# A decoder trunk in float32: the output gate's projection in pieces inside the doubling of the triangular solve, and the fine levels of the doubling on packed 32-column blocks

**Profile.** How to read it: one execution, slowest core, us unless ns; L and a number is a source line. 1 busy time by engine, 2 the same in 40 slices (tenths; PEclk the granted TensorE clock), 3 DMA queues, 4 the chain that set the end, 5 groups by cost and what they waited for, 6 DMA issues and landing times. The chain is left out here.

```text
span 2409.7 us, 46754 instructions
## 1 busy us (share of the span) xinstructions
PE 2094.8 (87%) x16154; PEld 1674.7 (69%) x16154; DVE 1529.1 (63%) x2561; ACT 1137.0 (47%) x1829; POOL 381.9 (16%) x364
## 2 busy tenths in 40 slices
PE   5989979899879899798998599956999999999950
PEld 4877868778758778687787388845777777666630
DVE  5674655746566646557366366775777776766657
ACT  5444534544354445345343323313666665555546
POOL 0201102011002021020110000002333332222200
PEclk9989979899789799798897799977999999999975
DMA  3101101011111011010110454425999999999969
GB/s 111 44 28 45 36 20 53 28 36 45 44 64 36 28 45 36 19 54 21 38 42 15 165 166 141 146 105 234 360 367 362 361 369 365 354 353 352 343 228 369
DMA packets 96444, 362.85 MB, mean 151 GB/s; under 512 B 18480, under 2 KB 34992, under 8 KB 71728
## 3 DMA queue, kind: packets, MB, share of 16 engines
q1 hardware_dynamic: 68656, 293.59, 33.7%
q0 software_dynamic: 20736, 41.99, 4.5%
q10 hardware_dynamic: 6912, 25.17, 2.6%
HBM read 327.12 MB, written 67.11 MB: 164 GB/s over the span
## 5 line engine op out<-in xcount | busy, mean ns | idle before, releaser
L907 PE MATMUL ps<-hT_hi,W_hi 128*128 128x512 f32 x1024 | 420.0, 410 | 15.4 <-issue 15.4
L909 PE MATMUL ps<-hT_hi,W_lo 128*128 128x512 f32 x1024 | 404.3, 395 | 1.1 <-issue 1.1
L908 PE MATMUL ps<-hT_lo,W_hi 128*128 128x512 f32 x1024 | 403.7, 394 | 0.0
L1792 DVE TENSOR_TENSOR e_w_lo<-e_wgu,e_w_hi 128x1024 fp32r<-128x1024 f32 x192 | 230.3, 1222 | 139.0 <-ACT e_w_hi L1738 130.8
L1738 ACT ACTIVATE e_w_hi<-e_wgu 128x1024 fp32r<-128x1024 f32 x192 | 198.0, 1056 | 188.0 <-DMA e_wgu<-in_w_up 101.7
L1855 PE MATMUL e_gu<-e_w_hi,e_x_hi 128*128 128x512 f32 x512 | 226.8, 443 | 10.2 <-DVE e_x_lo L1799 10.2
L907 PEld LDWEIGHTS ps<-hT_hi,W_hi 128*128 128x128 f32 x1024 | 196.2, 192 | 54.8 <-issue 20.4
L909 PEld LDWEIGHTS ps<-hT_hi,W_lo 128*128 128x128 f32 x1024 | 195.0, 190 | 44.5 <-issue 2.7
L908 PEld LDWEIGHTS ps<-hT_lo,W_hi 128*128 128x128 f32 x1024 | 196.0, 191 | 34.2
L1857 PE MATMUL e_gu<-e_w_hi,e_x_lo 128*128 128x512 f32 x512 | 201.4, 393 | 0.0
L1856 PE MATMUL e_gu<-e_w_lo,e_x_hi 128*128 128x512 f32 x512 | 200.6, 392 | 0.0
(11 more groups left out here) (366 smaller groups left out, 4272.3 us busy)
## 6 DMA issues: line engine op xcount, KB each, us to landing
e_wgu<-in_w_gate SPq DMA_DIRECT2D x48, 1024.0 KB, 9.4
e_wgu<-in_w_up SPq DMA_DIRECT2D x48, 1024.0 KB, 20.5
e_wd<-in_w_down SPq DMA_DIRECT2D x48, 1024.0 KB, 15.3
W<-in_w_proj SPq DMA_DIRECT2D x65, 512.0 KB, 3.7
k_wgu<-in_w_gate SPq DMA_DIRECT2D x16, 1024.0 KB, 9.0
k_wgu<-in_w_up SPq DMA_DIRECT2D x16, 1024.0 KB, 19.9
k_wd<-in_w_down SPq DMA_DIRECT2D x16, 1024.0 KB, 14.7
c_y<-tmp_y SPq DMA_DIRECT2D x16, 1024.0 KB, 15.5
```

Of the source, the lines that this page charges most:

```text
L907: mm(out, l_hi, r_hi, start=(k == 0), stop=False)
L908: mm(out, l_hi, r_lo, start=False, stop=False)
L909: return mm(out, l_lo, r_hi, start=False, stop=(k == KD - 1))
L1792: V.tensor_tensor(by_gate(part_of(w_lo, q)), raw_part(i, q), by_gate(part_of(w_hi, q)).bitcast(F32), ALU.subtract).then_inc(E["wlo"], 1)
```

**Starting point.**

| | before |
|---|---|
| median of 3 runs | 2413.75 us |
| profiled execution, own time | 2411.33 us |
| span of its profile | 2409.7 us |
| TensorE (PE) busy | 2094.8 us, 87% |
| PE weight loads (overlap PE) | 1674.7 us, 69% |
| VectorE (DVE) busy | 1529.1 us, 63% |
| ScalarE (ACT) busy | 1137.0 us, 47% |
| GpSimd (POOL) busy | 381.9 us, 16% |
| mean granted clock of TensorE | 0.91 of full |

**Computes.**

```python
def layer(h):
    proj = rmsnorm(h) @ w_in
    hq, hf, hi, hg, gqkv, gz, ga, gb = split(proj)      # each head: 128 columns of hq, hf, hi, hg, gq, gk, gv, gz
    o_hg = hgrn2_mixer(hq, hf, hi, lower_bounds)
    o_hg = o_hg * rsqrt(mean(o_hg**2) + eps) * w * silu(hg)     # hg is the output gate, "Z" in the kernel
    gq, gk, gv = silu(causal_conv(gqkv))                # 4 taps; then q and k are l2-normalised
    ...

def gated_deltanet_mixer(q, k, v, a, b_logit):          # by chunks; gc = cumsum of log decay, bc = beta
    dec = where(incl, exp(gc_t - gc_s), 0)
    a_mat = where(strict, bc * (kc @ kc.T) * dec, 0)
    rhs = concat([kc * (bc * exp(gc)), vc * bc])
    w_c, u_c = triangular_solve(I + a_mat, rhs)         # unit lower triangular
    qk = (qc @ kc.T) * dec
    def step(state, ...):
        v_new = u_n - w_n @ state
        o = qg_n @ state + qk_n @ v_new
        state = gend_n * state + kdec_n.T @ v_new
```

**Modification.** Of the eight projections of a head, that of the output gate (Z) moves from third place to seventh. It is done in eight parts of six products each, called inside `solve`: after the first products of levels 0 to 2 and after the second products of levels 0 to 4. The projections behind it move forward by one place, and the orders of the other jobs on TensorE, ScalarE and VectorE follow. For levels 0 to 4 the diagonal 32x32 blocks of a chunk are kept side by side in 32 columns (XK, YK, PK), so that merges, copies and transposes handle 128 columns of a group where they handled 512; before level 4's result is stored, the packed blocks are spread into a zeroed X_ by a mask.

```diff
+WEIGHT_ORDER = (0, 1, 3, 4, 5, 6, 2, 7)
...
-    jobs = pair("F", "Q", "Z") + level(0) + level(1) + pair("VF") + level(2) + level(3) + pair("V")
-    jobs += pair("Gq", "KL", "AF", "DS", "Gk", "GR")
-    jobs += [(("OH", g), 6 + g) for g in range(NG)] + [(("Gv", 0), None)]
-    jobs += pair("NH", "KT") + [(("Gv", 1), 7)] + pair("KK")
-    jobs += [(("QK", g), 6 + g) for g in range(NG)]
+    jobs = pair("F", "Q", "VF") + level(0) + level(1) + pair("Gq") + level(2) + level(3) + pair("V")
+    jobs += pair("Gk", "KL", "GR", "AF", "DS") + [(("Gv", 0), None)] + pair("KT", "KK", "QK")
+    jobs += [(("OH", g), 6 + g) for g in range(NG)] + [(("Gv", 1), None)] + pair("NH")
+    jobs += [(("Z", g), 6 + g) for g in range(NG)]
...
+        XK, YK = (Y_[:, i * NC * BLK:(i + 1) * NC * BLK].rearrange("p (c i) -> p c i", i=BLK) for i in range(2))
+        PK = PP[:, 0:NC * BLK].rearrange("p (c i) -> p c i", i=BLK)
...
+                            if l < 5:
+                                t.done(A(PK[:, g * CPG:(g + 1) * CPG], bank_at[("P", l, g)][:, 0:CPG * BLK]
+                                         .rearrange("p (c i) -> p c i", i=BLK), ACT.Copy), "P")
+                            else:
+                                t.done(A(gs(PP, g), bank_at[("P", l, g)][:], ACT.Copy), "P")
...
                     split(3)
                     decays(1)
                     t.wait("cum", 1)
-                    project_out("Z", "thZ", H["lf"], ACT.Tanh, scale=0.5)
+                    project_out("VF", "vf", H["lf"])
                     decays(2)
                     split(4)
                     decays(3)
...
                     t.wait("D", 6)
                     t.wait("qhat", 2)
                     t.done(A(H["kl"][:], H["d1"][:], ACT.Exp, scale=-1.0), "EL")
-                    t.wait("zh", 2)
-                    project_out("VF", "vf", H["lf"])
+                    project_out("Gq", "rawq", raw["q"], off=HALO)
+                    first_tap(0)
                     split(5)
                     project_out("V", "v", H["v"])
-                    project_out("Gq", "rawq", raw["q"], off=HALO)
-                    first_tap(0)
-                    project_out("KL", "klt", KLT)
-                    split(6)
                     t.wait("conv", 3)
                     t.done(A(tmp["q"], conv["q"], ACT.Tanh, scale=0.5), "thc")
                     project_out("Gk", "rawk", raw["k"], off=HALO)
                     first_tap(1)
+                    project_out("KL", "klt", KLT)
                     project_out("GR", "egr", EGR, ACT.Exp)
-                    split(7)
+                    split(6)
...
+                    split(7)
                     for l in range(4):
                         solve_out(l)
                     t.wait("conv", 9)
                     t.done(A(tmp["v"], conv["v"], ACT.Tanh, scale=0.5), "thc")
                     solve_out(4)
-                    split(8)
+                    project_out("Z", "thZ", H["lf"], ACT.Tanh, scale=0.5)
                     solve_out(5)
                     project_out("WT", "nw", NW, scale=-1.0)
+                    split(8)
                     t.wait("kw", 3)
+                    t.wait("zh", 2)
                     for c in range(NC):
                         t.wait("pVN", c + 1)
                         t.done(A(VN[:, c % 2, :], bank_at[("VN", c)][:, 0:P], ACT.Copy, scale=KN[:, K_W, c:c + 1]), "vn")
...
                         h = SOLVE_LEVELS[l + 1]
                         for g in range(NG):
-                            if l < 5:
+                            if l < 4:
                                 t.wait("pX", 2 * l + g + 1)
                                 t.hold()
-                                t.done(merge(V, X_, g, l + 1, False, half_data(bank_at[("X", l, g)][:], h, False)), "X")
-                                if l < 4:
-                                    t.wait("X", 2 * l + g + 1)
-                                    t.done(V.transpose(gs(Y_, g), gs(X_, g)), "yt")
+                                pairs = lambda ap: ap.rearrange("p c (b w) -> p c b w", w=2 * h)[:, :, :, 0:h]
+                                mk = msk[:, M_CMP + 16 * l:M_CMP + 16 * (l + 1)].rearrange("p (b w) -> p b w", w=h)
+                                t.done(V.copy_predicated(
+                                    pairs(XK[:, g * CPG:(g + 1) * CPG]), mk.unsqueeze(1).to_broadcast([P, CPG, 16 // h, h]),
+                                    pairs(bank_at[("X", l, g)][:, 0:CPG * BLK].rearrange("p (c i) -> p c i", i=BLK))), "X")
+                                t.wait("X", 2 * l + g + 1)
+                                t.done(V.transpose(YK[:, g * CPG:(g + 1) * CPG].rearrange("p c i -> p (c i)"),
+                                                   XK[:, g * CPG:(g + 1) * CPG].rearrange("p c i -> p (c i)")), "yt")
+                            elif l == 4:
+                                if g == 0:
+                                    t.wait("xz", 1)
+                                    for q in range(NG):
+                                        t.hold()
+                                        mk = msk[:, M_BLK:M_BLK + P].rearrange("p (b i) -> p b i", i=BLK).unsqueeze(1)
+                                        t.done(V.copy_predicated(
+                                            gs(X_, q).rearrange("p (c b i) -> p c b i", c=CPG, i=BLK),
+                                            mk.to_broadcast([P, CPG, P // BLK, BLK]),
+                                            XK[:, q * CPG:(q + 1) * CPG].unsqueeze(2)
+                                            .to_broadcast([P, CPG, P // BLK, BLK])), "xd")
+                                t.wait("pX", 2 * l + g + 1)
+                                t.wait("xd", g + 1)
+                                for b in (0, 64):
+                                    last = V.tensor_copy(
+                                        c4(gs(X_, g))[b + 32:b + 64, :, b:b + 32],
+                                        bank_at[("X", l, g)][b + 32:b + 64, 0:CPG * BLK].rearrange("p (c i) -> p c i", i=BLK))
+                                t.done(last, "X")
...
+                    conv_silu(0)
+                    for j in range(1, TAPS):
+                        conv_tap(1, j)
+                    for g in range(NG):
+                        t.wait("egr", g + 1)
+                        t.done(V.tensor_tensor(c4(gs(DM, g)), c4(bank_at[("GR", g)][:]), per_chunk(GC[:, KGC], g),
+                                               ALU.subtract), "dm")
                     for g in range(NG):
                         t.wait("pA", 9 + g)
                         t.wait("att", 7 + g)
...
+                    conv_silu(1)
...
                     split(6)
-                    conv_silu(0)
-                    for j in range(1, TAPS):
-                        conv_tap(1, j)
-                    for g in range(NG):
-                        t.wait("egr", g + 1)
-                        t.done(V.tensor_tensor(c4(gs(DM, g)), c4(bank_at[("GR", g)][:]), per_chunk(GC[:, KGC], g),
-                                               ALU.subtract), "dm")
-                    conv_silu(1)
-                    split(7)
-                    for g in range(NG):
-                        t.done(V.tensor_copy(c4(gs(Y_, g)), over_chunks(ident)), "eye")
+                    t.done(V.tensor_copy(YK, cst[:, C_UNIT:C_UNIT + BLK].unsqueeze(1).to_broadcast([P, NC, BLK])), "eye")
...
                         t.done(last, "at")
-                        t.wait("eye", g + 1)
-                        t.wait("at", g + 1)
+                    for g in range(NG):
+                        t.wait("pQK", g + 1)
+                        t.done(V.tensor_tensor(gs(QKD, g), bank_at[("QK", g)][:], gs(DECT, g), ALU.mult), "qkd")
+                    t.wait("eye", 1)
+                    t.wait("at", NG)
+                    for b in range(0, P, BLK):
                         t.hold()
-                        t.done(merge(V, Y_, g, 0, True, half_data(gs(AT_, g), 1, True)), "xy")
-                        t.wait("xy", g + 1)
-                        t.done(V.transpose(gs(X_, g), gs(Y_, g)), "yt")
-                    for l in range(6):
+                        mk = msk[b:b + BLK, M_SOLT + b // 2:M_SOLT + b // 2 + BLK // 2].unsqueeze(1)
+                        last = V.copy_predicated(YK[b:b + BLK, :, 1:BLK:2], mk.to_broadcast([BLK, NC, BLK // 2]),
+                                                 c4(AT_[:])[b:b + BLK, :, b + 1:b + BLK:2])
+                    t.done(last, "xy")
+                    t.wait("xy", 1)
+                    t.done(V.transpose(XK.rearrange("p c i -> p (c i)"), YK.rearrange("p c i -> p (c i)")), "yt")
+                    t.done(V.memset(X_[:], 0.0), "xz")
+                    for l in range(5):
                         solve_merge(l)
                         if l < 3:
                             conv_tap(2, l + 1)
                         if l == 3:
                             conv_silu(2)
```

(125 more changed lines are left out.)

6 lines of the change are left out of this document (removed).

**Outcome.** The edit saved 2.7% of the run time.

| | before | after |
|---|---|---|
| median | 2412.86 us (4 runs) | 2350.12 us (2344.04 to 2352.62, 4 runs) |
| ratio to before | | 0.9734, 95% interval 0.9701 to 0.9767 |
| profiled execution, own time | 2411.33 us | 2349.77 us |
| span of its profile | 2409.7 us | 2348.2 us |
| TensorE busy | 2094.8 us | 2055.5 us |

The kernel is 2.7% faster, some 62 us. Three stretches of the second head follow: the first two lie in its doubling, the third in the stage behind it (level 5 and the scan). Columns as in the earlier trace rows: PE, PEld, DVE, ACT, POOL busy with counts, then the granted clock.

A forecast was written before the change was run, and what follows sets the result against it. In the doubling TensorE was held short of work, waiting on ScalarE and VectorE, with its clock at 0.50. 7.6 + 3.3 + 1 - 3.5 = 8.4 us per head, times 8, took 2414 to 2347, rounded to 2350 us; range 2325 to 2395.

The forecast's parts named there:

- main step: In the doubling: one projection moved in as eight pieces, each longer than the wait it stands behind; 7.6 us per head vanish.
- Idle time of 7.6 us per head: TensorE's idle time at the doubling's two L981 groups, 53.2 us over seven heads, expected to vanish behind the pieces.
- The charge of 3.5 us per head for new waits: Deducted for gate's tanh before the last level's copies, a weight split inside the scan, and both groups' joined doubling start.
- That the pieces hold the clock in the doubling: In the doubling: dense pieces hold the clock at 1.00, so 576 small products cost 3.3 us less per head.
- The 14 ns forecast for after: In the doubling: cost of one small product at clock 1.00, giving 8.1 us for a head's 576.
- the 11.4 us per head put for before: In the doubling before the change: a head's 576 small products, at 19 ns each and clock 0.50.
- the other way that the prediction named: In the doubling: clock still 0.50, pieces cost 19 us more per head, about 2505 us; slower by over 0.5%: 0.09.
- That what follows the doubling gains 1 us: Behind the doubling, into the scan: about 1 us per head gained if the pieces hold the clock at 1.00.
- That a projection costs 19 us per head: The moved projection: 48 products of about 0.395 us, 19 us per head, in eight pieces of 2.4 us.
- The forecast of 8.4 us per head: Whole head: net gain of 7.6 + 3.3 + 1 - 3.5 us, times 8 heads, 67 us.

**Why the prediction was right.**

The prediction gave 2350 us and 2350.12 us were measured. Its main step holds, and the exact number is partly luck: several terms were off and cancelled.

The main cause. With the output gate's projection taken out of the doubling and done in one go ahead of it, the kernel took 2406.2 us; with the pieces inside but the doubling on full chunks it took 2355.3 us. So the pieces carry the gain. Every one of these kernels has the new order of the other work: with it the ratio to the kernel before is 0.9732 with the pieces alone, 0.9734 with pieces and packing, 0.9936 with packing alone and 0.9915 with neither. Of the 2.7%, about 0.85% (some 20 us) is thus the new order and about 1.8% (some 40 to 45 us) the pieces. The packed columns are worth nothing measurable here.

Idle time of 7.6 us per head, waits on copies and merges, would vanish: less than half of it did. All eight heads had 61.1 us ahead of the small products before and 36.5 us after. Of the 61.1 us, about 15 us were not waits on copies or merges but stops that no engine released. The old waits are nearly gone, but a new one of 3.8 us per head stands at the doubling's start, where ScalarE still has a norm, a table load, a copy, a tap and a weight split to do before level 0's copies.

The charge of 3.5 us per head for new waits (the gate's tanh, a weight split inside the scan, the joined start of both groups) named the wrong ones. What came was 4.4 us for ScalarE's copies (35.5 us in all, 3.8 us per head of it at that place), and 1.2 us per head ahead of a projection (9.5 us in all) for a bank that VectorE empties. With level 0's copies put first on ScalarE the kernel took 2330.3 us: a third more gain was there to be had.

That the pieces hold the clock in the doubling: right, but mis-sized. One small matmul fell from 22.9 to 14.7 ns, so 576 of them cost 4.7 us less per head where 3.3 us were forecast. The 14 ns forecast for after were close; the 11.4 us per head put for before were too low, as the groups of the kernel before give 92.1 us in seven heads, 13.2 us each. The granted clock stays at 1.00 but for 3.4 to 6.8 us per head at the new wait, where it stood at 0.50 for 20 to 31 us before. So the other way that the prediction named, a clock that stays low with the pieces inside, showed only in that stretch: a piece there took 2.6 to 2.9 us and not 1.6. The Trainium skill, "TensorE: Matmul & The Clock Gate", in the part on HAM oscillation, says that idle waits between bursts of matmuls put the array's clock back to its lower level. The trace agrees that the lower level comes with waits: with the gate's projection done in one go, the clock of the second head fell during the first stop, of 1.9 us, and rose again only behind the doubling. Whether the stops lowered it or the thin small products between them was not separated.

That what follows the doubling gains 1 us: this is the term that was most mis-sized. From level 5 to the scan's end a head took 31.5 us before and 27.5 us after, 4.0 us less, or 32 us in all, half of the whole gain. The low clock reached further into the last level, the transposes and the scan's start than was counted: in the kernel before it ended some 2 to 14 us behind the doubling, and the stage took 28.6 us where it ended soonest and 33 us where it ended last. With the pieces the clock is at 1.00 there and the stage takes 27.5 us in every head. With the new order alone it took 30.4 us on average, so by these profiles 2.9 of the 4.0 us are the pieces'.

That a projection costs 19 us per head: wrong. That was 48 times the mean duration of 0.395 us, but large products overlap: they start 0.23 us apart. A projection in one go takes 11.0 us in the trace. A piece takes 1.6 us at clock 1.00 (305.64 to 307.24 us in the trace) instead of 2.4 us, and 1.75 us on average over all 64. The error did no harm, as the projection was only moved, but the eight pieces cost 14.0 us where the whole cost 11.0, which the sum left out.

Together: 7.6 + 4.7 + 4.0 us per head to win, less 4.6 us of idle time that remained, 1.2 us of the bank's wait and 3.0 us for cutting the projection in pieces, gives 7.5 us; the heads differ by 7.7 us. The forecast of 8.4 us per head came near because what it left out on both sides, 4.4 us more from the clock and 5.3 us more in costs, nearly cancelled.

Why packing did nothing. Without pieces it did take away the waits on VectorE and ScalarE, 33 us in all, but TensorE then stood still for 42 us with nothing to release it where it had been 18 us, and the doubling took 19.3 us per head either way. These stops end 2.1 to 2.9 us after a 16 KB instruction packet begins, and 122 to 126 small matmuls, with their weight loads about 250 instructions, lie between two of them. The Trainium skill, "Runtime: NRT & Kernel Launch", in the part on instruction fetch, says that an engine's instructions are refilled in 16 KiB blocks of 256 and that crossing a block is mostly hidden; here the block size agrees, and the stops of 0.7 to 1.9 us in the trace do not look hidden. With the pieces there are no such stops in the doubling. That the supply of instructions causes the stops is strongly indicated: with 80 more small products per head in the doubling, and no pieces, each head had five stops instead of four, still 124 to 126 small matmuls apart though a level then held 160 of them and not 128. No run changed the supply itself, and the times did not tell: the 80 products cost 35 to 38 us both without and with the pieces. With pieces, packing has little to shorten, as the copies and merges of full width mostly hide behind pieces of 1.6 us. How the pieces' 40 to 45 us divide between waits, stops and clock was not measured by a run of its own. By the profiles of the new order alone and of the new order with pieces, 2.9 us of their 4.9 us per head lie behind the doubling, where the clock differs and TensorE's idle time does not (1.1 and 1.2 us per head). Pieces of another size or in other places were not tried.

**What to carry to other kernels.**

Where one engine runs a chain of tiny operations with waits between them, independent dense work cut into pieces longer than the waits can be worth more than shortening each wait, since it also holds TensorE's clock for the stage behind. Then look for what the new order puts in front of the chain's first step on the other engines, and for the PSUM bank that step gets. Size dense matmuls by the distance between their starts, not by their mean duration.

**What the runs showed of the hardware.**

Large products of 512 columns start 0.23 us apart at clock 1.00 and 0.43 us at 0.50, though their durations are 0.39 and 0.63 us. Dense runs of 32x32 products without waits, 122 to 126 matmuls with their weight loads in 2 to 3 us, were broken by stops of 0.4 to 1.9 us, at the same count of instructions in all eight heads, each ending 2.1 to 2.9 us after an instruction packet of 16 KB begins. At clock 1.00, 64 small matmuls spread over four corners of the array took 0.69 us, about 11 ns each; 16 more, each pair on a corner that the next product also uses, took 0.43 us longer, 27 ns each. In the kernels without the pieces the clock was back at 1.00 only 20 to 39 us after the first small product of a head; with the pieces inside it was down for at most 6.8 us.
